# Reordered waits, loads and one product moved to GpSimd in the head-pair loop of an RWKV-7 block

**Profiler page.** How to read it: one execution, slowest core, us unless ns; L and a number is a source line. 1 busy time by engine, 2 the same in 40 slices (tenths; PEclk the granted TensorE clock), 3 DMA queues, 4 the chain that set the end, 5 groups by cost and what they waited for, 6 DMA issues and landing times.

```text
span 2789.8 us, 68006 instructions
## 1 busy us (share of the span) xinstructions
PE 2634.1 (94%) x25416; PEld 2537.0 (91%) x25416; DVE 1644.8 (59%) x2737; ACT 1302.3 (47%) x1995; POOL 499.0 (18%) x806
## 2 busy tenths in 40 slices
PE   3899999999999879999899999889999999999997
PEld 2899999999999879999777777779999999999997
DVE  7766546664466487533465656435766456654664
ACT  1566434443344355433455555534666344433442
POOL 4222102220022300000012221222222012200222
PEclk7999999999999989999999999989999999999999
DMA  3554444444444544444101010044554545454544
GB/s 115 168 163 160 159 158 153 160 154 158 157 159 138 181 135 148 157 158 164 47 26 38 26 38 26 23 164 160 166 165 159 172 159 164 158 170 161 165 145 141
DMA packets 113711, 378.13 MB, mean 136 GB/s; under 512 B 12080, under 2 KB 22960, under 8 KB 113328
## 3 DMA queue, kind: packets, MB, share of 16 engines
q1 hardware_dynamic: 113584, 376.26, 40.8%
HBM read 363.61 MB, written 12.60 MB: 135 GB/s over the span
## 4 chain that ended last, share of the span: by engine, by line
PE 90%; DVE 5%; ACT 2%; issue 1%; POOL 0%; DVEq 0%; DMA 0%; ACTq 0%; POOLq 0%
PE bank L552 26%; PE bank L554 25%; PE bank L553 25%; PE bank L661 11%; DVE pext L1396 1%; PE bank L632 1%; DVE inv L1345 1%; DVE h_lo L1197 0%; PE bank L788 0%; PE bank L797 0%; PE bank L616 0%; PE bank L849 0%; DVE gram L1344 0%; DVE gram L1343 0%; ACT kp L1013 0%
## 5 line engine op out<-in xcount | busy, mean ns | idle before, releaser
L1147 DVE TENSOR_TENSOR wlo<-raw,whi 128x1024 fp32r<-128x1024 f32 (+1 forms) x672 | 801.9, 1198 | 666.9 <-ACT whi L872 646.5
L552 PE MATMUL bank<-h_hi,whi 128*128 128x290 f32 (+1 forms) x3520 | 1060.4, 301 | 41.3 <-DVE h_lo L1173 26.3
L872 ACT ACTIVATE whi<-raw 128x1024 fp32r<-128x1024 f32 (+1 forms) x672 | 689.8, 1033 | 830.5 <-PE bank L554 821.6
L554 PE MATMUL bank<-h_hi,wlo 128*128 128x290 f32 (+1 forms) x3520 | 1057.6, 300 | 0.0
L553 PE MATMUL bank<-h_lo,whi 128*128 128x290 f32 (+1 forms) x3520 | 1056.6, 300 | 0.0
L552 PEld LDWEIGHTS bank<-h_hi,whi 128*128 128x128 f32 x3520 | 668.5, 190 | 44.5 <-issue 30.5
L553 PEld LDWEIGHTS bank<-h_lo,whi 128*128 128x128 f32 x3520 | 669.0, 190 | 0.1
L554 PEld LDWEIGHTS bank<-h_hi,wlo 128*128 128x128 f32 x3520 | 668.9, 190 | 0.0
L552 PE MATMUL bank<-act_hi,whi 128*128 128x304 f32 (+1 forms) x1376 | 410.2, 298 | 0.9 <-DVE act_lo L1256 0.9
L554 PE MATMUL bank<-act_hi,wlo 128*128 128x304 f32 (+1 forms) x1376 | 410.5, 298 | 0.0
L553 PE MATMUL bank<-act_lo,whi 128*128 128x304 f32 (+1 forms) x1376 | 409.8, 298 | 0.0
(11 more groups left out here) (210 smaller groups left out, 3024.5 us busy)
## 6 DMA issues: line engine op xcount, KB each, us to landing
raw<-W_all SPq DMA_DIRECT2D x648, 512.0 KB, 3.3
raw<-W_all SPq DMA_DIRECT2D x32, 192.0 KB, 3.2
wkv_out<-sout SPq DMA_DIRECT2D x16, 288.0 KB, 2.2
l<-L_all SPq DMA_DIRECT2D x16, 256.0 KB, 2.8
s<-wkv_st SPq DMA_DIRECT2D x16, 256.0 KB, 2.9
x<-xT SPq DMA_DIRECT2D x4, 608.0 KB, 5.9
x_spill<-x SPq DMA_DIRECT2D x1, 2432.0 KB, 7.2
x<-x_spill SPq DMA_DIRECT2D x1, 2432.0 KB, 9.7
```

The lines of the kernel that those rows point to most:

```text
L552: mm_(acc, wh, xh, start=first, stop=False)
L554: return mm_(acc, wl, xh, start=False, stop=last)
L872: activation(WHI[q][:, 0:n], RAW[q][:, 0:n], ACT.Copy).then_inc(whi_ready, 1)
L1147: tt(WLO[q][:, 0:n], RAW[q][:, 0:n], WHI[q][:, 0:n].bitcast(f32), ALU.subtract).then_inc(wlo_ready, 1)
```

**Timings so far.**

- time, median of 3 (lowest to highest): 2791.96 us (2791.61 to 2793.48)
- profiled execution: time, span: 2791.61 us, 2789.8 us
- busy share PE, DVE, ACT, POOL: 94%, 59%, 47%, 18%
- mean granted TensorE clock: 0.976
- pipeline over pairs, 1460 to 1740 us: PE, DVE, ACT, POOL busy: 262.46, 163.66, 155.44, 61.60 of 280 us

**Computes.**

```python
def rwkv_mixer(h, shift_prev, S0, v_first, p, j):
    ...
    prev = jnp.concatenate([shift_prev[:, None].astype(h.dtype), h[:, :-1]], axis=1)
    xx = prev - h
    xr, xw, xk, xv, xa, xg = [h + xx * mu[i] for i in range(6)]
    r = xr @ p['rwkv_wr'][j]
    k = xk @ p['rwkv_wk'][j]
    v = xv @ p['rwkv_wv'][j]
    wlog = -jax.nn.softplus(-(p['rwkv_w0'][j] + jnp.tanh(xw @ p['rwkv_w1'][j]) @ p['rwkv_w2'][j]).astype(f32)) - 0.5
    decay = jnp.exp(-jnp.exp(wlog))
    ...
    a = jax.nn.sigmoid(p['rwkv_a0'][j] + (xa @ p['rwkv_a1'][j]) @ p['rwkv_a2'][j])
    g = jax.nn.sigmoid(xg @ p['rwkv_g1'][j]) @ p['rwkv_g2'][j]
    kk = heads(k * p['rwkv_kk'][j])
    kk = kk / jnp.maximum(jnp.sqrt(jnp.sum(kk * kk, axis=-1, keepdims=True)), 1e-12)
    k = k * (1.0 + (a - 1.0) * p['rwkv_ka'][j])
    ...
    S, y = wkv7_scan(S0.astype(f32), rh, heads(decay), kh, vh, -kk, kk * ah)
    mean = jnp.mean(y, axis=-1, keepdims=True)
    var = jnp.mean(jnp.square(y - mean), axis=-1, keepdims=True)
    yn = ((y - mean) * lax.rsqrt(var + GN_EPS)).reshape(B, T, D)
    yn = yn * p['rwkv_lnw'][j].astype(f32) + p['rwkv_lnb'][j].astype(f32)
    bonus = jnp.sum(rh * kh * p['rwkv_rk'][j].astype(f32), axis=-1, keepdims=True) * vh
    out = ((yn + bonus.reshape(B, T, D)).astype(h.dtype) * g) @ p['rwkv_wo'][j]
    return out, h[:, -1], S, v_first
```

**Patch.** On SyncE, `pair_io` stores `SOUT` before it loads `L2`, where it loaded `L2` first. On TensorE, the sum for the norm of the keys (`kksum`) moves from bank 3 to bank 4 and ahead of the two transpositions, with a wait on `stk_ready`; the wait on `kkmax_ready` moves from two places to the first update; and the wait on `bd_ready` moves ahead of all gram products. On ScalarE, the exponential of `SD` moves from the next iteration to the end of this one, and the wait on `gate_mm` moves ahead of the copies of the turned rows. The product `KP * k_all` moves from VectorE to GpSimd.

```diff
--- before.py
+++ after.py
@@ -517,11 +517,11 @@
 
             def pair_io(p, i, weights=True, states=True):
 
+                sp.wait_ge(fin_ready, p)
+                sp.dma_start(wkv_out[p - 1].rearrange("p (b n) -> p b n", b=9), SOUT).then_inc(wkv_stored, 16)
                 if weights:
                     sp.wait_ge(gg_ready, p + 1)
                     sp.dma_start(L2[i], L2_all[p + 2]).then_inc(l2_loaded[i], 16)
-                sp.wait_ge(fin_ready, p)
-                sp.dma_start(wkv_out[p - 1].rearrange("p (b n) -> p b n", b=9), SOUT).then_inc(wkv_stored, 16)
                 if states:
                     sp.dma_start(S0[1 - i], wkv_st[p + 1].rearrange("p (b n) -> p b n", b=NSEQ)).then_inc(s0_loaded[1 - i], 16)
 
@@ -680,10 +680,8 @@
                         pe.wait_ge(xset_ready[z], LV * t + l)
                     elif z == 0:
                         pe.wait_ge(x2_ready, t + 1)
-                    else:
-                        pe.wait_ge(kkmax_ready, made(t + 2))
-                        if later(j):
-                            pe.wait_ge(sout_ready, j)
+                    elif later(j):
+                        pe.wait_ge(sout_ready, j)
                     for i, c in enumerate(level_chunks(l, z)):
                         mm = heads(lambda r: bank[2 + z][r, C * i:C * i + C], lambda r: GR[par][r, c, 0, 1, :],
                                    lambda r: X[par][r, 0, c, :])
@@ -693,6 +691,7 @@
 
                     if l == 0 and z == 0:
                         pe.wait_ge(stk_ready, t + 1)
+                        pe.wait_ge(kkmax_ready, made(t + 2))
                     elif l == 0:
                         pe.wait_ge(tok_act, t + 1)
                     pe.wait_ge(t1_ready, 2 * LV * t + 2 * l + z + 1)
@@ -800,12 +799,12 @@
 
                 if operands:
                     pe.wait_ge(ar_ready, n + 1)
+                    pe.wait_ge(bd_ready, n + 1)
                     gram = lambda dst, at, rows, c: heads(lambda r: dst[r, at:at + 2 * C], lambda r: rows[r, C * c:C * c + C],
                                                           lambda r: AR[m][r, :, C * c:C * c + C])
                     for c in range(4):
                         gram(bank[2], 2 * C * c, BR, c)
                     gram(bank[3], 0, BR, 4)
-                    pe.wait_ge(bd_ready, n + 1)
                     gram(bank[3], 2 * C, KR, 4).then_inc(gram_b_mm, 1)
                     if inverse:
                         pe.wait_ge(xset_ready[0], LV * t + LV)
@@ -820,6 +819,11 @@
                     pe.wait_ge(*((ta_ready, n + 1) if operands else (gg_ready, PAIRS)))
                     pe.wait_ge(y_ready, j + 1)
                     head_sums(bank[7], YY[m]).then_inc(mean_mm, 1)
+                if ahead(t):
+                    if operands:
+                        pe.wait_ge(stk_ready, n + 1)
+                    pe.wait_ge(kksq_ready, n + 2)
+                    head_sums(bank[4], TB).then_inc(kksum_mm, 1)
                 if operands:
                     if chain:
                         pe.wait_ge(vx_ready, j + 1)
@@ -827,14 +831,9 @@
                     turned(bank[0], VR).then_inc(trans_mm, 1)
                     pe.wait_ge(xt2_ready, n + 1)
                     turned(bank[2], X[m][:, 1, :, :].rearrange("p c t -> p (c t)")).then_inc(x2_mm, 1)
-                if ahead(t):
-                    pe.wait_ge(kksq_ready, n + 2)
-                    head_sums(bank[3], TB).then_inc(kksum_mm, 1)
                 if chain:
                     pe.wait_ge(sax_ready, j + 1)
                     pe.wait_ge(vx_ready, j + 1)
-                    if ahead(t):
-                        pe.wait_ge(kkmax_ready, n + 2)
                     for lo, hi, dst in ((1, 9, bank[1][:, 0:NSEQ * C]), (0, 1, bank[3][:, 4 * C:5 * C])):
                         heads(lambda r: dst[r], lambda r: TK[m][0][r, CHUNKS - 1, :], lambda r: SAX[r, lo:hi, :], stop=False)
                         mm = heads(lambda r: dst[r], lambda r: TK[m][1][r, CHUNKS - 1, :], lambda r: VX[r, lo:hi, :], start=False)
@@ -981,10 +980,6 @@
                     if chain:
                         act.wait_ge(rhs_mm, c + 1)
                         activation(RHS, bank[1][:, 0:C], ACT.Copy).then_inc(rhs_ready, 1)
-                    if finish and s_ == 0:
-                        act.wait_ge(var_ready, t - 1)
-                        activation(SD, SD, ACT.Exp, scale=-0.5).then_inc(gnroot, 1)
-                    if chain:
                         if 0 < s_ < CHUNKS - 1:
                             act.wait_ge(s_ready, 4 * j + s_)
                             activation(SP, SS, ACT.Copy, scale=PEND[m][:, s_:s_ + 1]).then_inc(sp_ready, 1)
@@ -1039,13 +1034,15 @@
                     steps.wait()
                     activation(TC[:, 0:TOK], TC[:, 0:TOK], ACT.Exp, scale=-0.5, bias=0.5 * math.log(LN_SCALE))\
                         .then_inc(kkroot, 1)
+                if chain:
+                    act.wait_ge(var_ready, j + 1)
+                    activation(SD, SD, ACT.Exp, scale=-0.5).then_inc(gnroot, 1)
                 if operands:
+                    act.wait_ge(gate_mm, n + 1)
                     act.wait_ge(trans_bk_mm, n + 1)
                     for i in range(2):
                         ins = activation(TK[m][i], bank[5 + i][:, 0:PADTOK].rearrange("p (c t) -> p c t", c=CHUNKS), ACT.Copy)
                     ins.then_inc(tok_act, 1)
-                    act.wait_ge(gate_mm, n + 1)
-                    act.sem_inc(act_gate, 1)
                     activation(k_all[:, n, :], bank[7][:, 0:TOK], ACT.Copy).then_inc(gg_ready, 1)
 
             decay_bias = 0.5 * DECAY_SCALE
@@ -1329,8 +1326,6 @@
                     for z, d in zip(starts(AR[m][:, 1, :]), starts(NKK)):
                         ins = copy(z, d)
                     ins.then_inc(ar_ready, 1)
-                    vec.wait_ge(kr_ready, n + 1)
-                    tt(KP[:, T], KP[:, T], k_all[:, n, T], ALU.mult).then_inc(kp_ready, 1)
                     vec.wait_ge(kp_ready, n + 1)
                     tt(KR, KP, PIN, ALU.mult).then_inc(bd_ready, 1)
                     stt(TB[:, T], r_all[:, n, :], par("rk", n), KP[:, T], ALU.mult, ALU.mult).then_inc(rkk_ready, 1)
@@ -1352,7 +1347,7 @@
                     stt(YY[m], bank[7][:, T], -1.0 / HS, YY[m], ALU.mult, ALU.add).then_inc(centered, 1)
                 if ahead(t):
                     vec.wait_ge(kksum_mm, n + 2)
-                    ts(TC[:, T], bank[3][:, T], NORM_FLOOR, None, ALU.max).then_inc(kkmax_ready, 1)
+                    ts(TC[:, T], bank[4][:, T], NORM_FLOOR, None, ALU.max).then_inc(kkmax_ready, 1)
                 if operands:
                     vec.wait_ge(trans_mm, n + 1)
                     copy(TK[m][2], bank[0][:, 0:PADTOK].rearrange("p (c t) -> p c t", c=CHUNKS)).then_inc(tok_vec, 1)
@@ -1602,6 +1597,9 @@
                     nc.gpsimd.tensor_copy(PEND[par_][:, 0:4], PPT[:, C - 1:TAIL:C])
                     nc.gpsimd.tensor_copy(PEND[par_][:, 4:13], PPT[:, PROMPT - 1:TOK:TSAMPLE]).then_inc(pend_ready, 1)
                     nc.gpsimd.tensor_copy(AT[par_][:, 0:TAILP], AR[par_][:, 1, TAIL:PROMPT]).then_inc(at_ready, 1)
+                if operands:
+                    pool.wait_ge(kr_ready, n + 1)
+                    nc.gpsimd.tensor_tensor(KP[:, 0:TOK], KP[:, 0:TOK], k_all[:, n, :], ALU.mult).then_inc(kp_ready, 1)
                 if finish:
 
                     pool.wait_ge(affine, t - 1)
```

**Outcome.** New time over old: 1.0171, so slower.

| | before | after |
|---|---|---|
| time, median (lowest to highest) | 2791.78 us (2791.24 to 2793.48) | 2841.18 us (2839.45 to 2843.79) |
| profiled execution: time, span | 2791.61, 2789.8 us | 2834.88, 2833.1 us |
| busy share PE, DVE, ACT, POOL | 94%, 59%, 47%, 18% | 93%, 58%, 46%, 18% |
| mean granted TensorE clock | 0.976 | 0.970 |

The kernel became slower: 49.4 us by the medians above, which are of four executions each. Over all 13 executions of the changed kernel (2834.8 to 2843.8 us, median 2839.5) the ratio is 1.0171, 95% interval 1.0158 to 1.0184. The profiled execution is the second fastest of the 13, 43.3 us longer in span than the one before.

The account below looks back on a forecast made before the run. TensorE, busy almost throughout in a fixed order, was taken to bound the loop over 16 head pairs. Terms of 1.1, 0.5, 0.4 and 0.1 us made 2.1 us an iteration, 13 times: 27 us, so 2819 us, range 2808 to 2833.

Parts of the forecast that it names:

- the second-stage weights are loaded too late: Pair loop: load behind the store lands about 1586.9, its product stands at 1585.83; TensorE waits some 1.1 us, for 13 pairs.
- the sum was an ordinary iteration times 13: Pair loop: all terms together cost 2.1 us an iteration, taken 13 times, 27 us.
- Key sum ahead of the transpositions: TensorE's tail: key sum waits for VectorE's last gram product, so the next products start near 1607.7 instead of 1607.19; 0.5 us.
- Gram products waiting for the key rows: TensorE: gram products, started at 1600.47 before, would wait for key rows ending about 0.47 us before 1601.32; 0.4 us taken.
- GpSimd's product holds up a row of VectorE: Beside the gram products: named as making their 0.4 us loss larger; no size given.
- The later exponential on ScalarE: ScalarE: the exponential ahead of the copies adds perhaps 0.1 us an iteration.

**Why the prediction was wrong.**

The prediction was 2819 us with a range to 2833 us; measured were 2841.2 us, 49.4 us slower instead of 27. The direction and the largest cause were right, the size was not.

- **Main cause: the second-stage weights are loaded too late.** The prediction read from SyncE's order that the load for the very next iteration now goes out behind the store, lands after TensorE needs it, and costs 1.1 us an iteration. The mechanism is shown: the chain after the change runs through this load (2.84 us) into TensorE's product. With this load alone put back ahead of the store the changed kernel fell from 2841.2 to 2815.1 us, and with it alone made late the old kernel rose from 2792.3 to 2814.8. In that last kernel an ordinary iteration is 1.0 us longer, as forecast. But 13 times 1.1 us is 14 us, and the load costs 23 to 26 us (21.3 and 20.3 in the profiled executions). Part of what is missing is in single iterations where the load landed later still and the clock fell behind the wait: in one, 3.48 us instead of 2.84 for the load and 5.45 us instead of 4.18 for the 124 products behind it. The median time of a load was taken as that of every load, and the clock as constant.

- **The step that failed: the sum was an ordinary iteration times 13.** Per ordinary iteration it forecast 2.1 us; nine of twelve measured intervals between stores of states grew by 1.8 us, and the 13 intervals with a late load by 28.9 us together. That this is near the 27 us is in part luck: three of them are 0.9 to 2.0 us longer than the others by a lower clock and, in two, a later load, for which the sum had nothing. What it left out is the ends of the loop, 10.9 us ahead of the first store and 3.5 us behind the last late load's interval in the profiled execution, and the median of the timed executions lies another 6 us above that one. At the start no chain of states of an earlier pair fills TensorE, so each new wait is bare: ahead of the gram products it was idle for 2.38 us instead of 0.56, its clock then stood at 0.50 (1.2 GHz), and two groups of products took 2.40 and 2.38 us where they had taken 1.31 and 1.26. From the loop's first load to the first store it was idle 6.2 us longer and busy 5.3 us longer with the same products.

- **The clock.** The prediction had no term for it. TensorE was busy for 2645.6 us instead of 2634.1 with the same 25416 matrix products; by this estimate 11.5 of the 43.3 us in the profiled execution are clock, and the rest is waiting. The waits bring on both, as a run shows: with three more products per pair put into TensorE's waits, their results unread, the time fell from 2841.2 to 2828.5 us although work was added (in the profiled executions by 6.0 us, all of it at the two ends of the loop but for 0.5). The Trainium skill, "TensorE: Matmul & The Clock Gate", section "What's actually happening", puts it so: "the default state is throttled, and activity releases the throttle". The trace agrees, with the granted clock falling from 1.00 to 0.50 around the wait of 2.38 us.

- **Key sum ahead of the transpositions: forecast 0.5 us an iteration, shown to be 0.3, and more outside the ordinary iterations.** The reading that the sum for the norm of the keys must wait for VectorE's last gram product was right. With the load already back in place, moving the sum back as well gave 10.1 us (2815.1 to 2805.0): in the profiled executions 3.8 us of it ahead of the first store, 2.7 in the twelve intervals and 2.3 behind.

- **Gram products waiting for the key rows: forecast 0.4 us an iteration.** TensorE's start moved by 1.08 us, since GpSimd's product holds up a row of VectorE (1.09 us instead of 0.465); the prediction named that as a possibility and left it out of the sum. Yet 0.37 us came back behind it, because VectorE's later row then no longer met another operation of GpSimd: that row had taken 1.32 us and took 0.49. So the size came out by luck: with the load and the key sum put back an ordinary interval is 28.73 us instead of 28.37, which is 0.4 us for all that is left of the change. With the load back and the wait for the key rows moved behind the first gram products the kernel took 2810.1 us, 5.0 less than 2815.1, most of it clock: ahead of the first store the same products took 59.16 us instead of 62.86, and two intervals of 30.0 us became ordinary ones. The ordinary iteration didn't change, as another row of VectorE then took 1.29 us instead of 0.82 beside the same operation of GpSimd. The product on GpSimd by itself is worth 3.2 us (2838.0 with it back on VectorE), within the spread of the two kernels' runs.

- **What stays open.** These effects add up to 26 + 10 + 5 + 3 = 44 of 49 us, each measured beside a different remainder. The later exponential on ScalarE, for which 0.1 us was taken, wasn't tried by itself; but in the twelve intervals TensorE's waits for ScalarE are 2.3 us in all both before and after the change, and with load and key sum put back those ahead of the first store are 7.0 us instead of 6.9, so the traces show no cost of it on TensorE. It wasn't settled why the load lands late in some iterations only, nor why the clock fell behind some waits and not behind others of the same length.

**What to carry to other kernels.**

A load's place in the queue is part of its schedule: ask of every reordered wait on the issuing engine which iteration's data the load behind it brings, and how long after its issue that is read. Sum a pipelined loop as its filled iterations plus its ends, where other work doesn't cover a wait. A new wait on a TensorE that had none can cost its length and then a stretch at half clock behind it, so the range needs room on the slow side.

**What the runs showed of the hardware.**

- After a wait of 2.38 us TensorE's granted clock was 0.50; after one of 1.91 us in the pair loop the next 6.3 us had 0.73 on average. The length of the wait alone didn't decide it: a wait of 1.14 us came in each of the twelve intervals, and in one of them the clock was 0.50 behind it (20 products took 2.40 us instead of 1.31) and in the others 1.00. After a wait of 1.74 us it fell, and after one of 1.73 us it stayed at 1.00.
- A VectorE operation on two SBUF operands that started 0.07 us behind one of GpSimd took 1.09 us instead of 0.465, and in the second iteration, with two GpSimd operations in a row, 1.42. With VectorE shifted by half a microsecond this loss only moved from one row to another.
- A load of 256 KB behind a store of 288 KB took between 2.59 and 3.64 us from issue to landing in the 13 iterations after the change, and up to 4.34 us with the load alone made late.
